# Output scalings in the producing stage, bias products ahead of the residual sums, a later weight lead for 256 tokens, and a spare place for the first Down input

### What does this kernel compute?

```python
def hybrid_layer(...):
    h = post(h, swiglu(pre(h, m, 0, 0), ffn_wi[0], ffn_wo[0]), m, 0, 1, 0.5)     # and the same for the context hc
    u = pre(h, m, 3, 2)
    o = latent_mix(u @ w_in, kv_c, cos, sin, qk_g, rpb, conv_w, rows)            # rope attention, windowed attention with bias, conv
    h = post(h, o @ w_o, m, 3, 3, 1.0)
    h = post(h, swiglu(pre(h, m, 6, 4), ffn_wi[1], ffn_wo[1]), m, 6, 5, 0.5)
# pre(t)  = rms_norm(t, g) * (1 + scale) + shift
# post(t) = t + weight * gate * rms_norm(y, g)      over the 1024 channels of each token
# second block: SSD and mLSTM mixer, FFN, gated linear attention, FFN; the same norm before and after each
```

### What was edited?

- For 512 tokens `Residual` scaled five of eight banks in the producing stage and three in the next one, one ahead of the logarithm. All eight are now scaled in the producing stage, and the signal y_gained is gone.
- In the next stage, ScalarE's split of the second granule now always stands ahead of the squares of h.
- In Down for 256 tokens, ScalarE's part of the lead goes behind the squares of the output; VectorE's part goes into the next stage, half ahead of the residual update and half behind it.
- The first Down input for 512 tokens goes to a place of its own in two of the three FFN stages of 512 tokens.
- In the mixer stage the six bias products stand ahead of the norm's sums.

```diff
@@ -784,14 +784,11 @@
                     high_of(0)
                 else:
                     self.post.scalar(act)
-                    if self.n_s == 1:
-                        high_of(1)
+                    high_of(1)
                     for k in range(KD):
                         act.wait_ge(h_updated.sem, h_updated.at(k + 1))
                         act.activation(self.sq[:, k, :], h[:, k, 0:T], ACT.Square).then_inc(h_squared.sem, 1)
-                        if k == 2 and self.n_s == 2:
-                            high_of(1)
                     act.wait_ge(sum_ready.sem, sum_ready.at(1))
                     act_chain.link(act, act.activation(rstd[:, 0:T], self.sum_bank(), ACT.Ln, scale=1.0 / D, bias=eps[:, 0:1]))
                     act.activation(rstd[:, 0:T], rstd[:, 0:T], ACT.Exp, scale=-0.5).then_inc(h_squared.sem, 1)
...
@@ -841,12 +838,14 @@
                                                    in1=uh[:, k, 0:S], op0=ALU.add, op1=ALU.subtract)
                 ins.then_inc(u_ready.sem, 1)
-            def vector(self, dve, low_of):
+            def vector(self, dve, low_of, lead=lambda half: None):
                 if self.scales is not None:
                     self.scales(dve)
                     dve.wait_ge(gains.sem, gains.at(self.n_scales))
                 if self.post is not None:
+                    lead(0)
                     self.post.vector(dve)
+                    lead(1)
                     low_of(1)
                     dve.wait_ge(h_squared.sem, h_squared.at(KD + 1))
                 lag = 2
...
@@ -896,8 +895,6 @@
-            LATE = 3
-
             def __init__(self, T, scale, scales=None, n_scales=0):
                 self.T, self.scale, self.scales, self.n_scales = T, scale, scales, n_scales
                 self.n_s = T // S
...
@@ -927,7 +924,7 @@
                         act.wait_ge(y_added.sem, y_added.at(k - 2))
                     to = self.ysq[:, k % 2, :] if k else self.acc
                     act.activation(to, ps[:, k, 0:self.T], ACT.Square).then_inc(y_squared.sem, 1)
-                    if self.n_s == 2 and k < KD - self.LATE:
+                    if self.n_s == 2:
                         self.gain(act, k)
             def tail_gains(self, dve):
...
@@ -949,14 +946,9 @@
             def scalar(self, act):
                 T = self.T
-                late = list(range(KD - self.LATE, KD)) if self.n_s == 2 else []
-                for k in late[:1]:
-                    self.gain(act, k).then_inc(y_gained.sem, 1)
                 act.wait_ge(y_summed.sem, y_summed.at(1))
                 act_chain.link(act, act.activation(rstd[:, 0:T], self.sum_bank(), ACT.Ln, scale=1.0 / D, bias=eps[:, 0:1]))
                 act.activation(rstd[:, 0:T], rstd[:, 0:T], ACT.Exp, scale=-0.5).then_inc(y_rstd.sem, 1)
-                for k in late[1:]:
-                    self.gain(act, k).then_inc(y_gained.sem, 1)
             def tail_tensor(self, pe):
...
@@ -970,8 +962,6 @@
                 dve.wait_ge(y_rstd.sem, y_rstd.at(1))
                 for k in range(KD):
                     if self.n_s == 2:
-                        if k >= KD - self.LATE:
-                            dve.wait_ge(y_gained.sem, y_gained.at(k + 1 - (KD - self.LATE)))
                         ins = dve.tensor_tensor(self.y[:, k, :], self.y[:, k, :], rstd[:, 0:T], ALU.mult)
                     else:
                         ins = dve.scalar_tensor_tensor(out=self.y[:, k, :], in0=ps[:, k, 0:T], scalar=self.scale(k, 0), in1=rstd[:, 0:T],
...
@@ -1047,6 +1035,8 @@
             def inputs(self, g):
                 c = (2 * g) % KD
                 to = slice(self.at, self.at + self.T)
+                if g == 0 and self.spare is not None:
+                    return self.x[:, 0:2, 0:self.T], self.spare[0][:, :, :], self.spare[1][:, :, :]
                 return self.x[:, 2 * g:2 * g + 2, 0:self.T], uh[:, c:c + 2, to], ul[:, c:c + 2, to]
             def weights_high(self, act, g):
...
@@ -1068,7 +1058,7 @@
             def input_high(self, act, g):
                 with after(self.up_key):
-                    if g < 2 and self.T == T2:
+                    if g < 2 and self.T == T2 and (g or self.spare is None):
                         act.wait_ge(prod.sem, prod.at(0))
...
@@ -1091,10 +1081,14 @@
                     with after(self.up_key):
                         self.weights_high(act, g)
                     self.input_high(act, g)
-                if self.next_key is not None:
+                def lead():
                     with after(self.up_key), after(self.key):
                         lead_high(act, self.next_key)
+                if self.next_key is not None and self.T == T2:
+                    lead()
                 self.post.tail_scalar(act, self.bank_ready)
+                if self.next_key is not None and self.T == S:
+                    lead()
             def vector(self, dve):
                 self.input_low(dve, 1)
...
@@ -1245,12 +1239,18 @@
             return (turn, k + lead) if k + lead < 4 else (turn + 1, k + lead - 4)
-        def ffn1(l, f, norm, tail, bands_of=None, ada=None):
+        def spare_input(name, at):
+
+            return [sb(f"{name}_{part}", [P, 2, T2], F32R, at=arena_at + 4 * (at + i * 2 * T2)) for i, part in enumerate(("high", "low"))]
+
+        spare_beside_bands, spare_of_bands = spare_input("spare_beside_bands", ADA.start), spare_input("spare_of_bands", MID.at)
+
+        def ffn1(l, f, norm, tail, bands_of=None, ada=None, spare=None):
             T = norm.T
             key = ("up", l, f)
-            down = Down(key, ("down", l, f), mid, T, tail, dve_free, ada)
+            down = Down(key, ("down", l, f), mid, T, tail, dve_free, ada, spare)
             pairs = 4 if ada is None else 2
             with stage() as block:
                 @block.sync
...
@@ -1534,7 +1534,16 @@
                 def _(dve):
                     def split_one(g):
                         split_low(dve, g, *granule(g), side(key, g))
-                    norm.vector(dve, split_one)
+
+                    def split_lead(half):
+                        raw, shaped = granule(0)
+                        ks = slice(half * KD // 2, (half + 1) * KD // 2)
+                        dve.wait_ge(high.sem, high.at(1))
+                        vh, vl = shaped(wh[side(key, 0)]), shaped(wl[side(key, 0)])
+                        ins = dve.tensor_tensor(vl[:, ks, :], raw[:, ks, :], vh[:, ks, :], ALU.subtract)
+                        if half:
+                            ins.then_inc(split.sem, 1)
+                    norm.vector(dve, split_one, split_lead)
                     steps(split_one, lambda g: take(dve, 1, dve_free, g), beside.vector(dve) if beside else lambda g: None)
             norm.done()
...
@@ -1847,9 +1856,9 @@
                         return multiply(pe, ps[:, m, 0:T], [((vh[:, kk, c], vl[:, kk, c]), (uh[:, kk, 0:T], ul[:, kk, 0:T])) for kk in ks],
                                         start=start, stop=stop, before=before if m <= 2 else None)
-                    norm.tensor(pe)
                     for hh in range(B_HEADS):
                         pe.matmul(ps[:, 2 + hh, :], flip, bands[:, hh, :], start=True, stop=True).then_inc(flipped.sem, 1)
+                    norm.tensor(pe)
                     for h in range(HALVES):
                         dense(h)
                         if h in sum_after:
...
@@ -3339,9 +3348,11 @@
         ffn2_r = [residual2(i, 3) for i in range(2)]
         for l in range(DEPTH):
             following = ("up", l + 1, 0) if l < DEPTH - 1 else "ab_in"
-            program += [lambda l=l: ffn1(l, 0, norm1(l, 0, 0, post=last_r[l - 1] if l else None), (first_r[l], ("in", l)), l, adas.get((l, 0))),
+            program += [lambda l=l: ffn1(l, 0, norm1(l, 0, 0, post=last_r[l - 1] if l else None), (first_r[l], ("in", l)), l, adas.get((l, 0)),
+                                       spare_beside_bands if (l, 0) not in adas else None),
                         lambda l=l: latent(l, norm1(l, 3, 2, post=first_r[l]), (mixer_r[l], ("up", l, 1))),
-                        lambda l=l, f=following: ffn1(l, 1, norm1(l, 6, 4, T_of(l), mixer_r[l]), (last_r[l], f), ada=adas.get((l, 1)))]
+                        lambda l=l, f=following: ffn1(l, 1, norm1(l, 6, 4, T_of(l), mixer_r[l]), (last_r[l], f), ada=adas.get((l, 1)),
+                                               spare=spare_of_bands if T_of(l) == T2 else None)]
         w_ab = Wide("ab_out", flat_h, flat_l, 2 * KD, S, (mixer2_r[0], ("up2", 0)))
         program += [lambda: ab_project(norm2(0, 0, last_r[DEPTH - 1])),
                     ssd_gates, lambda: ssd_prepare(w_ab), ssd_scan, mlstm_prepare, mlstm, lambda: ab_out(w_ab),
```

More of the change, by code:

```diff
@@ L209, in __init__ @@
             def __init__(self, start=0):
-                self.at = start
+                self.start = self.at = start
             def take(self, *shape):
@@ L280, in two_blocks @@
             "input_high_parts", "input_ready", "gains_ready"))
```

(10 more changed lines are left out.)

### Where does the old version spend its time?

How to read it: one execution, slowest core, us unless ns; L and a number is a source line. 1 busy time by engine, 2 the same in 40 slices (tenths; PEclk the granted TensorE clock), 3 DMA queues, 4 the chain that set the end, 5 groups by cost and what they waited for, 6 DMA issues and landing times. The chain is left out here.

```text
span 2857.9 us, 39471 instructions
## 1 busy us (share of the span) xinstructions
PE 2675.7 (94%) x16572; PEld 2283.5 (80%) x16572; DVE 1302.4 (46%) x1657; ACT 1179.5 (41%) x1630; POOL 42.4 (1%) x80
## 2 busy tenths in 40 slices
PE   5999999999899999999998989989977899898999
PEld 2677786877677787788786889989966899897998
DVE  3222235454422234422236564455646576565774
ACT  3222225444422224422226455444355465443664
POOL 2000000000000000100000000000000000000000
PEclk8999999999999999999999999999988999899999
DMA  8666422211466522423222135535500355341453
GB/s 279 209 220 221 155 74 89 60 60 63 145 220 221 199 89 80 107 88 97 96 86 89 60 119 165 185 137 177 165 17 30 118 177 177 124 159 60 147 176 118
DMA packets 277450, 375.50 MB, mean 131 GB/s; under 512 B 11052, under 2 KB 232728, under 8 KB 277184
## 3 DMA queue, kind: packets, MB, share of 16 engines
q1 hardware_dynamic: 228528, 300.50, 31.5%
q10 hardware_dynamic: 46576, 69.26, 7.3%
q0 software_dynamic: 2208, 3.73, 0.8%
HBM read 372.33 MB, written 1.16 MB: 131 GB/s over the span
## 5 line engine op out<-in xcount | busy, mean ns | idle before, releaser
L467 PE MATMUL ps<-uh,wh 128*128 128x256 f32 (+1 forms) x4160 | 1394.7, 335 | 55.2 <-DVE ul L838 31.0
L468 PE MATMUL ps<-ul,wh 128*128 128x256 f32 (+1 forms) x4160 | 1378.3, 331 | 0.0
L469 PE MATMUL ps<-uh,wl 128*128 128x256 f32 (+1 forms) x4160 | 1377.0, 331 | 0.0
L467 PEld LDWEIGHTS ps<-uh,wh 128*128 128x128 f32 x4160 | 798.0, 192 | 171.1 <-issue 43.4
L458 DVE TENSOR_TENSOR wl<-ring,wh 128x2048 fp32r<-128x2048 f32 x212 | 481.9, 2274 | 869.9 <-ACT wh L453 765.1
L469 PEld LDWEIGHTS ps<-uh,wl 128*128 128x128 f32 x4160 | 798.0, 192 | 72.7
L468 PEld LDWEIGHTS ps<-ul,wh 128*128 128x128 f32 x4160 | 798.7, 192 | 69.1 <-issue 0.7
L453 ACT ACTIVATE wh<-ring 128x2048 fp32r<-128x2048 f32 x156 | 298.3, 1914 | 694.4 <-PE ps L469 370.5
L1059 DVE TENSOR_TENSOR wl<-ring,wh 128x2048 fp32r<-128x2048 f32 x66 | 151.3, 2292 | 320.0 <-ACT uh L1077 284.2
L1056 ACT ACTIVATE wh<-ring 128x2048 fp32r<-128x2048 f32 x66 | 126.3, 1914 | 338.4 <-PE ps L469 319.0
L1529 ACT ACTIVATE wh<-ring 128x2048 fp32r<-128x2048 f32 (+2 forms) x38 | 70.0, 1842 | 122.2 <-PE ps L469 122.1
(11 more groups left out here) (318 smaller groups left out, 2022.4 us busy)
## 6 DMA issues: line engine op xcount, KB each, us to landing
ring<-in_ffn_wi_dram SPq DMA_DIRECT2D x88, 1024.0 KB, 7.5
arena<-in_w_ada_dram ACTq DMA_DIRECT2D x42, 1536.0 KB, 6.6
ring<-in_ffn_w_up_dram SPq DMA_DIRECT2D x44, 1024.0 KB, 7.0
ring<-in_ffn_wo_dram SPq DMA_DIRECT2D x20, 2048.0 KB, 7.8
ring<-in_ab_w_in_dram SPq DMA_DIRECT2D x13, 2048.0 KB, 7.9
ring<-in_ffn_w_down_dram SPq DMA_DIRECT2D x10, 2048.0 KB, 7.8
ring<-in_c_w_in_dram SPq DMA_DIRECT2D x6, 2048.0 KB, 7.9
ring<-in_w_in_dram SPq DMA_DIRECT2D x20, 512.0 KB, 6.0
```

The source lines that it names most:

```text
L467: pe.matmul(to, sh, mh, start=start and n == 0, stop=False)
L468: pe.matmul(to, sh, ml, start=False, stop=False)
L469: mm = pe.matmul(to, sl, mh, start=False, stop=stop and last)
```

### How fast was the old version?

| | |
|---|---|
| time, median of 3 runs | 2856.47 us (2855.07 to 2865.26) |
| the profiled execution, its time | 2859.69 us |
| its span | 2857.9 us |
| PE busy | 2675.7 us, 94% |
| DVE, ACT busy | 46%, 41% |
| PE's wait for the first Down input, layer 0, second FFN | 1.75 us |
| granted TensorE clock, mean | 0.967 |

### Did it help?

New time over old: 0.996, so close to no change.

| | before | after |
|---|---|---|
| time, median of 8 runs each | 2859.97 us (2853.14 to 2865.26) | 2848.16 us (2842.8 to 2851.89) |
| ratio of the runs | | 0.996, 95% interval 0.9946 to 0.9973 |
| span of the profiled execution | 2857.9 us | 2849.4 us |
| mean granted clock in that execution | 0.967 | 0.965 |

The kernel is about 0.4% faster: 11.6 us between the means of the runs, 11.8 us between the medians, with an interval of 8 to 15 us. The profiled execution shows only 8.5 us of that.

What follows compares the result with a forecast made beforehand. TensorE, busy 94% of the span, waits at stage handovers. Savings of 5.7 + 4.1 + 2.9 + 1.0 = 13.7 us, less 0.5 us for queued squares, give 13.2 us: 2843.3 us, range 2838.5 to 2849.5.

Steps and rivals of the forecast that it cites:

- The lead: 256-token stages: TensorE's waits of 4.60 and 3.37 us before the output norm's sum shrink, saving 3.3 and 2.4 us.
- VectorE's two halves: VectorE's halves of the 256-token lead: they lie under other waits, but for about 0.3 us.
- The spare place: Down: first input split under the last up products, removing waits of 2.41 and 1.75 us; 4.1 us saved in sum.
- The scaling: Four 512-token boundaries: no scaling ahead of the logarithm, which comes 0.7 us sooner, 2.9 us in all.
- The 0.5 us that the forecast took off: Squares queue behind the added scalings, taking 0.5 us off the summed saving.
- The bias products in front: Two mixer stages: fill TensorE's idle stretch, sums gain some 1 us each, projection starts at half clock; net 1.0 us.
- The slower kernel that the forecast feared: All six boundaries: idle stretches bring 5 us more half clock, costing 2.5 us each, 15 us; about 2858 us.

### Why was the prediction right, and where it missed?

The forecast was 13.2 us less, 2843.3 us; measured were 2848.16 us, 11.6 us less (8 to 15). Of the 4.9 us between the two times 3.5 us lie in the start of the sum: it began from 2856.47 us, the median of three runs, and over eight runs the kernel before took 2859.97 us. The main cause of the gain is three waits that went out of the path, and each shows in the traces: TensorE's wait for squares behind the 256-token lead (4.60 and 3.37 us before, 0.22 us after), its wait for the first Down input (2.41 and 1.75 us before, none after), and the scaling ahead of the logarithm (0.73 us at each of four boundaries). Besides the two kernels, six variants were profiled, with one part of the change alone or one part undone or doubled. Where a stage is given "at full clock", half of the time in which TensorE was busy at half clock is taken off.

**The lead, said to save 3.3 and 2.4 us: right in its own stages, and part of it given back behind.** Before, TensorE waited 4.60 and 3.37 us for squares that ScalarE and VectorE made only after the lead; after, 0.22 us. At full clock, the last FFN of the first block took 199.4 to 200.0 us in the four kernels with the early lead and 196.3 to 196.8 us in the four with the late one, the first FFN of the second block 200.2 to 200.4 against 197.9 us: 3.2 and 2.4 us. The forecast was right to charge ScalarE's 1.90 us split, which now ends the stage 0.8 us later than the sums would. What it sized too small is the stage behind. It priced VectorE's two halves at 0.3 us, but VectorE's queue there grew: half a split, then the next granule's split of 2.28 us, and only then the first input, while the square sum's result was ready. The changed kernel shows it:
```profile
1901.06 1.22 DVE L1543 TENSOR_TENSOR wl<-ring,wh 128x1024 fp32r<-128x1024 f32 x1
1902.20 2.28 DVE L458 TENSOR_TENSOR wl<-ring,wh 128x2048 fp32r<-128x2048 f32 x1
1903.04 0.47 ACT L793 ACTIVATE rstd<-ps,eps 128x256 f32<-128x256 f32 x1 [1.45 <-PE ps L820]
1903.54 0.42 ACT L794 ACTIVATE rstd<-rstd 128x256 f32<-128x256 f32 x1
1904.40 1.26 DVE L828 SCALAR_TENSOR_TENSOR arena<-h,cols,rstd 128x256 f32<-128x256 f32 x3
```
The root was ready at 1903.96 and VectorE came to it at 1904.40. The SSD and mLSTM stage's first product started 12.07 us after the output norm's logarithm in three of the four kernels with the late lead. With the early lead it was 11.15 to 11.16 us in the two in which TensorE did 3.3 us of the sums at half clock, and 12.2 to 12.3 us in the two in which it did 5.5 us of them so. So the late lead costs 0.9 us there, or nothing where the half clock had delayed the sums anyway. Whether this reaches the end of that stage is not shown: the stretch took 348.1 us on average with the late lead and 346.1 us without, but the two groups overlap (346.8 to 349.2 and 344.1 to 348.7). Behind the second boundary nothing was given back: from output norm to output norm the gated linear attention took 169.1 us before and after. With the late lead as the only change the kernel was 4 us faster (1.4 to 6.6 us).

The wait came from the order of the queues. Before, ScalarE stood idle for 6.25 us until the weights of the lead had landed, split them from 1895.05 on and made its first square at 1896.87; its fourth waited until VectorE, too, had finished its split. In the changed kernel ScalarE made the eight squares as the banks came, the first one 5.2 us before the sum. The Trainium skill, page "PSUM — Partial Sum Buffer", section "Engine vs sequencer instructions", says that the queues of ScalarE and VectorE are strictly first in, first out. The trace agrees: no square overtook the split before, and the first input stood 0.44 us behind one after.

**The spare place, said to save 4.1 us: right.** The waits of 2.41 and 1.75 us before the first Down product are gone; with the spare place alone the two stages were 2.1 and 2.3 us shorter at full clock, and TensorE had no new wait behind.

**The scaling, said to save 2.9 us: right.** From the end of a stage's last product to the logarithm it took 3.18 to 3.36 us at the four 512-token boundaries in the three kernels with the old scaling and 2.46 to 2.63 us in the five with the new one: 0.73 us each, 2.9 us. Where the stretch before the logarithm has no clock spell, it is shorter by as much (231.96 against 232.66 us, three kernels each). The 0.5 us that the forecast took off for squares behind the added scalings do not show: the 0.73 us are net of them. Moving the other scalings and the second granule's split to the front gave nothing more, as forecast: the last square of h ended 11.84 to 11.85 us after the logarithm in both mixer stages of all eight kernels.

**The bias products in front, said to save 1.0 us net: this step failed.** The forecast held that the sums, kept at full clock, end some 1 us earlier in each mixer stage and that the projection's start at half clock takes half of it back. Both halves came out otherwise. The sums did run at full clock (8.03 us instead of 10.11 us for the 16 matmuls), but they cannot end before the last square, which VectorE's chain of sixteen operations sets. From logarithm to logarithm it took 13.3 us with the bias products in front. With them behind it was 13.3 to 13.5 us where TensorE worked up to 4.6 us of it at half clock, and 14.0 to 14.2 us where it worked 5.6 to 6.0 us so: 0 to 0.9 us saved in a stage, 0.7 us for both on average. And at the projection, whose inputs come no faster, the half clock cost nothing in three of the four mixer stages in which it fell there: in the changed kernel the first sum of the heads' squares came 20.27 us after the second logarithm, and with the bias products made twice, so that TensorE was busy up to it and had a granted clock of 1.00 (2.4 GHz), 20.28 us. In the fourth, with 6.1 us of work at 0.50 (1.2 GHz), it came after 21.33 us, 1.1 us later. In the time nothing of this shows: with the bias products put back behind the sums the changed kernel took 2846.6 us, beside 2848.2 us.

**The slower kernel that the forecast feared** (the half clock for 5 us more at all six boundaries, 15 us lost) did not come. From logarithm to logarithm the profiled execution took 14.22 us before and 13.32 us after at the first mixer stage, 13.49 and 13.31 us at the second, 13.65 and 13.64, 13.40 and 13.32 us at the two FFN stages behind 512 tokens, and 9.58 and 8.96, 9.15 and 9.10 us behind the two late leads: it grew nowhere.

**Size.** The parts add up to 3.2 + 2.4 - 0.7 us for the lead, 4.3 us for the spare place (what the two stages lose at full clock with both parts, 5.8 us, less 0.73 us each for the scaling) and 2.9 us for the scaling: 12.1 us, beside 11.6 us measured. The 0.7 us is the SSD and mLSTM stretch at full clock (328.9 against 328.3 us). The kernels with one part alone, taken at their raw ratios, would add up to 20 us. Their mean granted clocks were 0.9677 (lead), 0.9686 (spare place) and 0.9697 (scaling), against 0.9671 before and 0.9670 for the whole change. Over the 25 runs of the kernel before, a run was 1.4 us shorter for each 0.001 of mean clock (a straight line through them, correlation -0.81). Set to one clock by that slope, the differences from the mean of these 25 runs (4.6, 7.3 and 7.7 us) become 3.7, 5.1 and 3.9 us, 12.8 us in all, and that of the whole change 12.4 us (its runs were taken apart from the 25). Whether the higher clock of the kernels with one part was chance or comes with the part is open. Unchanged work differed with the clock, too: the last FFN's input norm took 8.2 us in five of the eight profiled kernels and 9.8 to 9.9 us in three. The Trainium skill, page "TensorE: Matmul & The Clock Gate", section "What's actually happening", says that the gate's observation runs freely and does not start with the kernel. The trace agrees in so far as the same work met the half clock in some executions for longer than in others.

### What carries over to other kernels?

Look at the end of each stage for work of the next stage that stands in an in-order queue ahead of what closes this one; moving it behind is worth the wait less its own length, and what it displaces must be followed into the next stage's queues. A spell at half clock costs only as far as the matrix engine sets the pace: ask what else the work waits for before pricing it, and before filling idle stretches to keep the clock up. Here 3.4 us of work at half clock cost nothing at a place where 6.1 us cost 1.1 us. A wait that got longer is not yet a loss: look whether what it waits for came later, or whether the wait only began sooner. For changes of half a per cent, compare stage by stage and set the clock beside each: 25 runs of one kernel lay up to 11.6 us apart, mostly in step with their mean clock (correlation -0.81).

### What was not expected of the hardware?

The time at half clock is a large and changing part of the kernel. In the profiled execution of the kernel before, half of TensorE's busy time at a granted clock of 0.50 adds up to 68 us, in the changed one to 75 us, though the products are the same and the second is 8.5 us shorter. This is the most that the half clock can have cost; some of it was free, as at the projections. In the first FFN of layer 1 the spell after the idle stretch ended within 1155.00:1156.00 before and within 1153.00:1154.00 after, having begun at 1151.95 and at 1147.14; first the kernel before, then the changed one, in windows of 1 us:
```profile
1151.00:1152.00 1.00, 0.04 (x1) 0.97 1.07 381
1152.00:1153.00 1.00, 1.00 (x3) 0.50 1.12 359
...
1155.00:1156.00 1.00, 1.00 (x5) 0.82 1.06 224
```
```profile
1147.00:1148.00 1.00, 0.23 (x1) 0.57 1.08 342
1148.00:1149.00 1.00, 1.00 (x3) 0.50 1.15 330
...
1153.00:1154.00 1.00, 1.00 (x4) 0.52 1.03 267
```
The first product began at 1151.96 and 1147.77. From there TensorE worked 3.4 us at half clock in one and 6.2 us in the other, and that stage shows 1.8 us of gain raw and 3.2 us at full clock.
